# Feed-forward: GpSimd multiplies the gate by the norm factor, VectorE multiplies the up columns from PSUM into the slot

## The chip, the cores and the metric
The kernel runs on the 8 cores of one Trainium2 chip. Each core has five engines that run their own queues: TensorE (PE in the profile, its weight loads PEld), VectorE (DVE), ScalarE (ACT), GpSimd (POOL) and SyncE (SP). Matmul results stand in PSUM, 8 banks of 128 x 512 float32, which GpSimd doesn't read here; everything else stands in SBUF. The metric is the device time of the slowest core, in microseconds. The cores don't talk to each other: each has half of one prompt sequence and 16 sample sequences.

## The reference
One layer: mixer, cross-attention, then a feed-forward with a causal three-tap convolution on the gate. The change is in the feed-forward. `hn` is the RMS-normed row: the row times its gain times one factor per token, 1/sqrt(mean square).

```python
def causal_conv(u, prev, w):
    full = jnp.concatenate([prev.astype(u.dtype), u], axis=1)
    y = sum(w[i] * full[:, i:i + t] for i in range(CONV_WIDTH))
    return y, full[:, -(CONV_WIDTH - 1):]

def conv_ffn(hn, prev, w_g, w_u, c_w, c_b, w_d):
    gc, new_prev = causal_conv(hn @ w_g, prev, c_w)
    return (jax.nn.silu(gc + c_b) * (hn @ w_u)) @ w_d, new_prev
```

D_MODEL is 2048 and D_FF 5632. The token factor is the same for all 2048 inputs of a token, so it can be multiplied in behind the matmuls.

## The kernel before
Each core holds 1092 token columns (64 of samples, 4 of overlap, 1024 of the prompt) with features on the 128 partitions. The 5632 feed-forward features are 44 units of 128, `fc` 0 to 43. For a unit TensorE makes the gate columns (`g`, 16 x 3 matmuls) and then the up columns (`u`, 16 x 3 matmuls), each into one of two PSUM sets, `pa` and `pb`, of three banks; the two sets alternate, and `claim` (called by `pe_unit`) makes TensorE wait until the set's former tile is free. In the trace shown below `g` goes to pb and `u` to pa. The token factor stands in `rstdf` (float32, 128 x 1092). Units below `JOIN` (21) work on columns 64 to 1091, in two DVE instructions (686 and 342 columns); later units on all 1092, in one.

What the engines do for a unit, each in its own queue:

- DVE, `dve_fgu`: `gs` = g x `rstdf` from PSUM (`by_rstd`, which frees g's set), a small multiply on 4 overlap columns, two taps of the convolution added into `cc` (SCALAR_TENSOR_TENSOR on SBUF), then `ub` = u x `rstdf` from PSUM, which frees u's set. For fc 0 `ub` is made right behind `gs`.
- ACT, `act_fgu`: the last tap and the bias into `cc`, and after DVE's taps `cc` = silu(`cc`).
- POOL, in `pool_after`: first `pool_load`, which issues the weight loads that this unit's slabs let in (each waits for TensorE to be done with an old slab, here mostly with this same unit's), then `aslot(fc)` = `ub` x `cc` in bfloat16, the operand of the down matmuls.

`gs`, `cc` and `ub` are single buffers. The fixed list `AFTER_MIX` gives the order of all work behind the mixer, and each engine walks it: `('fgu', fc)` is a unit, `('d', gi, dm)` a down tile (group `gi` of 4 or 8 units, output block `dm` 0 to 15). DVE adds a down tile from PSUM into `RH` (`dve_d`). Groups end with units 3, 11, 19, 27, 35 and 43; the 16 down tiles of a group stand one unit later, behind fgu 4, 12, 20 and 28, and those of the fifth group behind fgu 43. The first down tile goes into pb, the second into pa, the set of the up columns before it. Steps of the samples (`sK`, `sX`, `sW`, `ag`, `a0`, `a1`, `a2` and others) stand between. `pe_last` makes the down tiles of the last group.

Of the kernel before, what the change touches and what calls it, by code (L numbers as in the profile page):

```python
# [6 lines left out]
F32 = mybir.dt.float32  # L7
# [4 lines left out]
MUL, ADD = ALU.mult, ALU.add  # L12
# [3 lines left out]
NT = 1092  # L16
# [27 lines left out]
JOIN = 21  # L44
# [11 lines left out]
class Count:  # L56
# [9 lines left out]
    def up(self, name, *steps):  # L66
        by = 16 if name in DMA_SEMS else 1
        self.n[name] += by
        for s in steps:
            assert s not in self.done, s  # L70
            self.done[s] = (name, self.n[name])
        return self.sem[name], by

    def at(self, *step):
        if not self.seen:
            return self.sem['const'], 1
        name, value = self.seen[step]
        return self.sem[name], value
# [208 lines left out]
def build():  # L287
    plan = write_program({})[1]
    nc, again = write_program(plan)
    assert again == plan  # L290
    return nc


def write_program(plan):
# [4 lines left out]
    up, at = cnt.up, cnt.at  # L299
    pe, act, dve, pool, sp = nc.tensor, nc.scalar, nc.vector, nc.gpsimd, nc.sync  # L300
# [73 lines left out]
    Eo = Xo + 8192  # L374
# [20 lines left out]
    SETS = [pa, pb]  # L395
# [3 lines left out]
    def t3(t, c=3):  # L399
        return t.rearrange("p (c t) -> p c t", c=c)  # L400
# [72 lines left out]
    rstdf, accf, gtl, pcg = Fz["rstdf"], Fz["accf"], Fz["gtl"], Fz["pcg"]  # L473
    sqf = [place_at("sqf%d" % i, [128, NT], F32, o) for i, o in enumerate([Eo, Eo + 4384, Eo + 8768, Zo])]
    gs = place_at("gs", [128, NT], F32, Eo)
    cc = place_at("cc", [128, NT], F32, Eo + 4384)
    ub = place_at("ub", [128, NT], F32, Eo + 8768)
    sq2 = [place_at("sq2%d" % i, [128, 512], F32, Eo + 2048 * i) for i in range(4)]
    acce = place_at("acce", [128, NT], F32, Eo + 8768)
    asm = place_at("asm", [128, 20, 64], BF16, Eo + 13152)  # L480
# [81 lines left out]
    bank = {}  # L562
# [556 lines left out]
    def aslot(fc):  # L1119
        return RB[:, fc % 9 if fc < 28 else (fc - 27) % 16, :]  # L1120
# [654 lines left out]
    def TT(out, a, b, op):  # L1775
        return dve.tensor_tensor(out=out, in0=a, in1=b, op=op)  # L1776

    def TS(out, a, s, op=MUL):
        return dve.tensor_scalar(out=out, in0=a, scalar1=s, scalar2=None, op0=op)  # L1779

    def STT(out, a, s, b, op0, op1):
        return dve.scalar_tensor_tensor(out=out, in0=a, scalar=s, in1=b, op0=op0, op1=op1)  # L1782
# [490 lines left out]
        else:  # L2273
            TT(asm[:, f0:f0 + n, :], ub4[:, 0:n, :], cc4[:, 0:n, :], MUL).then_inc(*up('dve_smp', ('as', b)))

    def by_rstd(out, s, lo, *steps):
        if lo:
            TT(out[:, 64:750].rearrange("p (c t) -> p c t", c=2), SETS[s][:, 0:2, 0:343], rstdf[:, 64:750].rearrange("p (c t) -> p c t", c=2), MUL)
            i_ = TT(out[:, 750:NT], SETS[s][:, 2, 0:342], rstdf[:, 750:NT], MUL)
        else:  # L2280
            i_ = TT(t3(out[:, :]), SETS[s][:, :, 0:364], t3(rstdf[:, :]), MUL)
        i_.then_inc(*up('dve_ffn', *steps))

    def dve_fgu(fc):
        lo = 64 if fc < JOIN else 0
        if fc == 0:
            dve.wait_ge(*at('rstdf', 2))
            dve.wait_ge(*at('pcg'))
        if fc == JOIN:
            dve.wait_ge(*at('rstds'))  # L2290
        dve.wait_ge(*at('g', fc))
        if fc > 0:
            dve.wait_ge(*at('fcv', fc - 1))
            dve.wait_ge(*at('cc0', fc - 1))
        by_rstd(gs, bank['g', fc] // 3, lo, ('gs', fc), ('free', 'g', fc))
        s = bank['u', fc] // 3
        if fc == 0:
            dve.wait_ge(*at('u', 0))
            by_rstd(ub, s, lo, ('ub', 0), ('free', 'u', 0))
        dve.wait_ge(*at('gs', fc))  # L2300
        TS(gs[:, 64:68], gs[:, 64:68], ovm[:, 0:1]).then_inc(*up('dve_ffn', ('gs2', fc)))
        if lo:
            dve.wait_ge(*at('cc0', fc))
            STT(cc[:, 65:NT], gs[:, 64:NT - 1], fcw[:, 1, fc:fc + 1], cc[:, 65:NT], MUL, ADD).then_inc(*up('dve_ffn', ('fcv', fc, 'a')))
            dve.wait_ge(*at('fcv', fc, 'a'))
            STT(cc[:, 66:NT], gs[:, 64:NT - 2], fcw[:, 0, fc:fc + 1], cc[:, 66:NT], MUL, ADD).then_inc(*up('dve_ffn', ('fcv', fc)))
        else:
            dve_taps(cc, gs, fcw, fc, pcg[:, fc, :].rearrange("p (s r) -> p s r", s=16), 'dve_ffn', 'fcv', ('cc0', fc))
# [86 lines left out]
    def pool_load(upto):  # L2395

        done = order.index(index[upto]) + 1 if order else -1
        while next_slab[0] < len(places) and places[next_slab[0]][3] <= done:
            pool_slab()

    def pool_slab():
        i = next_slab[0]
        next_slab[0] += 1
        r, x, after = places[i][0:3] if places else (0, 0, 0)
        if after >= 0:
            pool.wait_ge(*at('used', after))
        pool.dma_start(out=slab_flat(i), in_=slabs[i][1]).then_inc(*up('slab%d' % (i % NSLAB), ('slab', i)))  # L2407
# [49 lines left out]
    def pool_after():  # L2457
        for j in range(8):
            pool_load(('out', j))
        pool.wait_ge(*at('o_conv'))  # L2460
        pool.wait_ge(*at('ogs', 14))
        pool.wait_ge(*at('ogs', 15))
        pool.wait_ge(*at('go', 8))
        pool.wait_ge(*at('h1', KC - 1))
        pool.memset(qpad[:, :, :], 0.0)
        pool.memset(qov[:, :, :], 0.0)
        pool.memset(PTs[:, :, :], 0.0).then_inc(*up('pool_att', ('zeros',)))
        for ev in AFTER_MIX:
            of = SLABS_OF(ev)
            if ev[0] == 'd':  # L2470
                nb = 32 // (FG[ev[1]][1] - FG[ev[1]][0])
                of = [('fd', fd_at[ev[1]] + ev[2] // nb)] if ev[2] % nb == nb - 1 else []
            for key in of:
                pool_load(key)
            if ev[0] == 'fgu':
                fc = ev[1]
                lo = 64 if fc < JOIN else 0
                pool.wait_ge(*at('ub', fc))
                pool.wait_ge(*at('cc', fc))
                pool.tensor_tensor(out=aslot(fc)[:, lo:NT], in0=ub[:, lo:NT], in1=cc[:, lo:NT], op=MUL).then_inc(*up('pool_ffn', ('aslot', fc)))  # L2480
# [266 lines left out]
```

## Time and profile before

| | |
|---|---|
| time, median of 3 runs | 1946.84 us (1945.94 to 2204.68) |
| profiled execution: its time | 1950.5 us |
| its slowest core: span, mean TensorE clock | 1949.4 us, 0.987 |
| spans of all cores | 1939.8 to 1949.4 us |
| PE busy | 1868.6 us (96%) |
| DVE busy | 902.3 us (46%) |
| ACT busy | 505.4 us (26%) |
| POOL busy | 327.3 us (17%) |

The 1950.5 us are the time of the profiled execution; the span of 1949.4 us runs from the first to the last instruction on its slowest core, core 3. All rows are of that core. A row of the timeline gives start, duration, engine, line, what is written and read with its shape, how many merged instructions, and in brackets how long the engine stood idle before and what ended that. "L591" is the matmul helper, "L1776" the helper of every DVE tensor_tensor, "L1782" that of the taps, "L2407" a weight load issued by POOL. A tile's name loses its number: `s_RB` is here an `aslot`.

### The profile page before, as it was taken

The page shows a single profiled execution, that of the slowest core. Times are in us where ns is not written, and L with a number is a line of the kernel's source. Part 1 is how long each engine was busy: PE and PEld are TensorE (multiplying, and loading weights), DVE is VectorE, ACT ScalarE, POOL GpSimd, SP SyncE. Part 2 cuts the span into 40 slices and gives each one's busy share as a digit, 9 for nine tenths or more (in the row PEclk, how much of TensorE's full clock was granted, in tenths as well). Part 3 has the DMA queues.
Part 4 walks back from the last instruction along what each step waited for, and adds up shares of the span by engine and source line. Part 5 has one row for each costly group of instructions (what it writes and reads, how often), then busy time and mean ns, then how long its engine had stood idle before and what let it go on. Part 6 is the DMA issues. An engine that isn't in the chain of part 4 may idle for free.

```text
span 1949.4 us, 35534 instructions; the slowest of 8 cores (1939.8 to 1949.4 us)
## 1 busy us (share of the span) xinstructions
PE 1868.6 (96%) x14252; PEld 1212.9 (62%) x14252; DVE 902.3 (46%) x1425; ACT 505.4 (26%) x802; POOL 327.3 (17%) x378
## 2 busy tenths in 40 slices
PE   5799999999999999989999999999999999999995
PEld 3566766677666664544666666666666666666654
DVE  3674345455433334437363343434445345544347
ACT  4564332233103232246212101210121022211043
POOL 1000000211200010000212211220122012222047
PEclk9899999999999999999999999999999999999998
DMA  8855499987868479898688889789777778778715
GB/s 223 205 134 95 104 204 226 179 156 144 156 129 215 89 133 173 142 171 152 126 135 143 155 148 153 139 145 159 140 135 136 132 131 152 133 134 152 138 24 185
DMA packets 59906, 288.66 MB, mean 148 GB/s; under 512 B 6448, under 2 KB 13152, under 8 KB 37600
## 3 DMA queue, kind: packets, MB, share of 16 engines
q0 software_dynamic: 37680, 225.67, 67.6%
q1 hardware_dynamic: 19760, 56.51, 9.1%
q10 hardware_dynamic: 2304, 4.20, 0.6%
q8 instruction: 116, 1.90, 0.4%
q14 instruction: 46, 0.38, 0.1%
HBM read 489.06 MB, written 22.96 MB: 263 GB/s over the span
## 4 chain that ended last, share of the span: by engine, by line
PE 86%; DMA 6%; DVE 4%; issue 2%; ACT 1%; POOL 0%; DVEq 0%; SPq 0%; ACTq 0%; POOLq 0%
PE pa L591 46%; PE pb L591 34%; PE pc L591 3%; DMA s_stg<-x_all 3%; PE pd L591 2%; DMA s_ws<-w_fgu 2%; DMA s_ws<-w_conv 1%; DMA s_ws<-cache_mem_k 1%; DVE s_RH L1782 1%; DVE s_accf L1776 1%; DVE s_t L1782 1%; DMA s_ws<-w_xm 1%; DVE s_acc L1776 0%; DVE s_RH L1776 0%; ACT s_t L1480 0%
## 5 line engine op out<-in xcount | busy, mean ns | idle before, releaser
L591 PE MATMUL pa<-s_RA,s_ws 128*128 128x364 bf16 (+3 forms) x3872 | 596.0, 311 | 6.4 <-DVE s_ostg L1776 3.8
L591 PEld LDWEIGHTS pa<-s_RA,s_ws 128*128 128x128 bf16 x3872 | 365.3, 97 | 211.5 <-issue 12.3
L591 PE MATMUL pb<-s_RA,s_ws 128*128 128x364 bf16 (+3 forms) x2432 | 366.7, 308 | 5.3 <-DMA s_ws<-w_fgu 3.6
L591 PEld LDWEIGHTS pb<-s_RA,s_ws 128*128 128x128 bf16 x2432 | 225.6, 97 | 130.6 <-issue 10.8
L591 PE MATMUL pb<-s_RB,s_ws 128*128 128x364 bf16 (+4 forms) x1440 | 230.9, 315 | 3.1 <-DVE s_RH L1776 1.6
L591 PE MATMUL pa<-s_RB,s_ws 128*128 128x364 bf16 (+4 forms) x1440 | 229.9, 314 | 3.4 <-DVE s_RH L1776 3.4
L591 PEld LDWEIGHTS pa<-s_RB,s_ws 128*128 128x128 bf16 x1440 | 139.5, 97 | 82.7 <-issue 4.0
L591 PEld LDWEIGHTS pb<-s_RB,s_ws 128*128 128x128 bf16 x1440 | 138.6, 97 | 83.4 <-issue 7.0
L1776 DVE TENSOR_TENSOR s_gs<-pb,s_rstdf 128x686 f32<-128x686 f32 (+1 forms) x65 | 57.0, 903 | 260.6 <-PE pb L591 255.7
L1782 DVE SCALAR_TENSOR_TENSOR s_cc<-s_gs,s_cf,s_cc 128x1026 f32<-128x1026 f32 (+3 forms) x176 | 139.8, 833 | 70.4 <-ACT s_cc L1691 67.6
L1776 DVE TENSOR_TENSOR s_RH<-pb,s_RH 128x686 f32<-128x686 f32 (+5 forms) x114 | 94.8, 849 | 133.7 <-PE pb L591 133.7
L1776 DVE TENSOR_TENSOR s_RH<-pa,s_RH 128x686 f32<-128x686 f32 (+4 forms) x112 | 94.4, 861 | 119.2 <-PE pa L591 119.2
L2480 POOL TENSOR_TENSOR s_RB<-s_ub,s_cc 128x1092 bf16<-128x1092 f32 (+1 forms) x44 | 106.7, 2426 | 35.7 <-DVE s_ub L1776 23.8
L2407 POOL DMA_DIRECT2D s_ws<-w_fgu x65 | 35.4, 545 | 457.3 <-PE pa L591 415.3
L1694 ACT ACTIVATE s_cc<-s_cc 128x1092 f32<-128x1092 f32 (+1 forms) x44 | 47.9, 1090 | 131.8 <-DVE s_cc L1782 131.8
L1776 DVE TENSOR_TENSOR s_ub<-pa,s_rstdf 128x686 f32<-128x686 f32 (+1 forms) x65 | 56.9, 903 | 34.2 <-PE pa L591 34.2
L1776 DVE TENSOR_TENSOR s_t<-pa,s_rstd 128x364 f32<-128x364 f32 x72 | 38.2, 534 | 67.2 <-PE pa L591 63.5
L591 PE MATMUL pa<-s_memTt,s_ws 128*128 128x256 bf16 x512 | 58.5, 273 | 0.0
L1691 ACT ACTIVATE s_cc<-s_gs,s_cf 128x1092 f32<-128x1092 f32 (+1 forms) x44 | 56.1, 1274 | 8.5 <-DVE s_gs L1779 6.5
L1687 ACT COPY s_gtl<-s_gs 128x2 f32<-128x2 f32 x44 | 8.4, 190 | 186.9 <-DVE s_gs L1776 186.9
L2407 POOL DMA_DIRECT2D s_ws<-w_fd x32 | 17.6, 550 | 217.2 <-PE pa L591 216.0
L591 PEld LDWEIGHTS pa<-s_memTt,s_ws 128*128 128x128 bf16 x512 | 49.8, 98 | 6.5
(386 smaller groups left out, 1859.1 us busy)
## 6 DMA issues: line engine op xcount, KB each, us to landing
s_ws<-w_fgu POOLq DMA_DIRECT2D x65, 1024.0 KB, 9.7
s_ws<-w_fd POOLq DMA_DIRECT2D x32, 1024.0 KB, 9.9
s_ws<-w_xo POOLq DMA_DIRECT2D x16, 1024.0 KB, 15.2
s_ws<-cache_mem_k POOLq DMA_DIRECT2D x16, 1024.0 KB, 13.0
s_ws<-cache_mem_v POOLq DMA_DIRECT2D x16, 1024.0 KB, 11.2
s_ws<-w_conv POOLq DMA_DIRECT2D x24, 512.0 KB, 7.3
s_RH<-x_all SPq DMA_DIRECT2D x16, 546.0 KB, 15.4
s_s0b<-state_gla SPq DMA_DIRECT2D x16, 512.0 KB, 6.7
```

The source lines that it names most:

```text
L591: return pe.matmul(out, lhsT=lhsT, rhs=rhs, start=first, stop=last, skip_group_check=True)
L1687: act.copy(out=gtl[:, fc, 32:34], in_=gs[:, NT - 2:NT]).then_inc(*up('act_ffn', ('gtl', fc)))
L1691: act.activation(out=cc[:, lo:NT], in_=gs[:, lo:NT], func=AF.Identity, scale=fcw[:, 2, fc:fc + 1], bias=fcb[:, fc:fc + 1]).then_inc(*up('a ...
L1694: act.activation(out=cc[:, lo:NT], in_=cc[:, lo:NT], func=AF.Silu).then_inc(*up('act_ffn', ('cc', fc)))
L1776: return dve.tensor_tensor(out=out, in0=a, in1=b, op=op)
L1782: return dve.scalar_tensor_tensor(out=out, in0=a, scalar=s, in1=b, op0=op0, op1=op1)
L2407: pool.dma_start(out=slab_flat(i), in_=slabs[i][1]).then_inc(*up('slab%d' % (i % NSLAB), ('slab', i)))
L2480: pool.tensor_tensor(out=aslot(fc)[:, lo:NT], in0=ub[:, lo:NT], in1=cc[:, lo:NT], op=MUL).then_inc(*up('pool_ffn', ('aslot', fc)))
```

## The change
`by_rstd` becomes `by_row`, which takes the row to multiply by. `gs` is made as before. POOL now multiplies `cc` by `rstdf` in place, in float32, as soon as ScalarE's silu is done (step `cr`), and DVE multiplies the up columns in PSUM by `cc` straight into `aslot(fc)`. The buffer `ub` is gone. DVE's up multiply waits for `u` and for `cr`; for fc 0 it moves behind the taps, where it stands for all other units.

```diff
-    ub = place_at("ub", [128, NT], F32, Eo + 8768)
...
-    def by_rstd(out, s, lo, *steps):
+    def by_row(out, s, lo, row, *steps):
         if lo:
-            TT(out[:, 64:750].rearrange("p (c t) -> p c t", c=2), SETS[s][:, 0:2, 0:343], rstdf[:, 64:750].rearrange("p (c t) -> p c t", c=2), MUL)
-            i_ = TT(out[:, 750:NT], SETS[s][:, 2, 0:342], rstdf[:, 750:NT], MUL)
+            TT(out[:, 64:750].rearrange("p (c t) -> p c t", c=2), SETS[s][:, 0:2, 0:343], row[:, 64:750].rearrange("p (c t) -> p c t", c=2), MUL)
+            i_ = TT(out[:, 750:NT], SETS[s][:, 2, 0:342], row[:, 750:NT], MUL)
         else:
-            i_ = TT(t3(out[:, :]), SETS[s][:, :, 0:364], t3(rstdf[:, :]), MUL)
+            i_ = TT(t3(out[:, :]), SETS[s][:, :, 0:364], t3(row[:, :]), MUL)
         i_.then_inc(*up('dve_ffn', *steps))
...
-        by_rstd(gs, bank['g', fc] // 3, lo, ('gs', fc), ('free', 'g', fc))
+        by_row(gs, bank['g', fc] // 3, lo, rstdf, ('gs', fc), ('free', 'g', fc))
         s = bank['u', fc] // 3
-        if fc == 0:
-            dve.wait_ge(*at('u', 0))
-            by_rstd(ub, s, lo, ('ub', 0), ('free', 'u', 0))
...
-        if fc > 0:
-            dve.wait_ge(*at('u', fc))
-            dve.wait_ge(*at('aslot', fc - 1))
-            by_rstd(ub, s, lo, ('ub', fc), ('free', 'u', fc))
+        dve.wait_ge(*at('u', fc))
+        dve.wait_ge(*at('cr', fc))
+        by_row(aslot(fc), s, lo, cc, ('aslot', fc), ('free', 'u', fc))
...
-                pool.wait_ge(*at('ub', fc))
+                if fc == JOIN:
+                    pool.wait_ge(*at('rstds'))
                 pool.wait_ge(*at('cc', fc))
-                pool.tensor_tensor(out=aslot(fc)[:, lo:NT], in0=ub[:, lo:NT], in1=cc[:, lo:NT], op=MUL).then_inc(*up('pool_ffn', ('aslot', fc)))
+                pool.tensor_tensor(out=cc[:, lo:NT], in0=cc[:, lo:NT], in1=rstdf[:, lo:NT], op=MUL).then_inc(*up('pool_ffn', ('cr', fc)))
```

DVE's queue at unit 0 and the start of unit 1, before:

```order
L1776 TENSOR_TENSOR s_gs<-pb,s_rstdf 128x342
L1776 TENSOR_TENSOR s_ub<-pa,s_rstdf 128x686
L1776 TENSOR_TENSOR s_ub<-pa,s_rstdf 128x342
L1779 TENSOR_SCALAR s_gs<-s_gs,s_cf 128x4
L1782 SCALAR_TENSOR_TENSOR s_cc<-s_gs,s_cf,s_cc 128x1027
L1782 SCALAR_TENSOR_TENSOR s_cc<-s_gs,s_cf,s_cc 128x1026
L1776 TENSOR_TENSOR s_gs<-pb,s_rstdf 128x686
```

The same place in the changed kernel:

```order
L1775 TENSOR_TENSOR s_gs<-pb,s_rstdf 128x342
L1778 TENSOR_SCALAR s_gs<-s_gs,s_cf 128x4
L1781 SCALAR_TENSOR_TENSOR s_cc<-s_gs,s_cf,s_cc 128x1027
L1781 SCALAR_TENSOR_TENSOR s_cc<-s_gs,s_cf,s_cc 128x1026
L1775 TENSOR_TENSOR s_RB<-pa,s_cc 128x686
L1775 TENSOR_TENSOR s_RB<-pa,s_cc 128x342
L1775 TENSOR_TENSOR s_gs<-pb,s_rstdf 128x686
```

The read of pa moved from in front of the taps to behind them, and it reads `cc`.

DVE's queue at the first handover from units to down tiles (end of unit 4, the softmax step `sX` of a sample head, down tiles 0 and 1), in the changed kernel; before, its first two rows write `s_ub` and read `s_rstdf`, and the order is the same:

```order
L1775 TENSOR_TENSOR s_RB<-pa,s_cc 128x686
L1775 TENSOR_TENSOR s_RB<-pa,s_cc 128x342
L2223 TENSOR_REDUCE s_stat<-pc 128x1
L2149 RECIPROCAL s_stat<-s_stat 128x1
L1778 TENSOR_SCALAR s_Ps<-s_Ps,s_stat 128x256
L1775 TENSOR_TENSOR s_RH<-pb,s_RH 128x686
L1775 TENSOR_TENSOR s_RH<-pb,s_RH 128x342
L1775 TENSOR_TENSOR s_RH<-pa,s_RH 128x686
```

Nothing moved there but the operands: the softmax step and the adds of the down tiles stand behind an instruction that now waits for POOL.

POOL's queue there (units 3 and 4), in the changed kernel; before, the rows of L2476 were L2480 with `s_RB<-s_ub,s_cc`, in the same places among the loads:

```order
L2402 DMA s_ws<-w_fd 128x4096
L2476 TENSOR_TENSOR s_cc<-s_cc,s_rstdf 128x1028
L2402 DMA s_ws<-w_xo 128x4096
L2402 DMA s_ws<-w_fd 128x4096
L2476 TENSOR_TENSOR s_cc<-s_cc,s_rstdf 128x1028
L2402 DMA s_ws<-w_xo 128x4096
```

POOL's multiply still stands behind the load of its own unit. The queues of TensorE, ScalarE and SyncE hold the same instructions in the same order as before.

## Rows read from the trace of the kernel before

**Rows 1.** The page, busy time: engine, busy us (share of the span), instructions.

```profile
PE 1868.6 (96%) x14252; PEld 1212.9 (62%) x14252; DVE 902.3 (46%) x1425; ACT 505.4 (26%) x802; POOL 327.3 (17%) x378
```

**Rows 2.** Timeline of unit 14, columns as in the profile section above.

```profile
1221.45 1.06 ACT L1694 ACTIVATE s_cc<-s_cc 128x1028 f32<-128x1028 f32 x1 [2.88 <-DVE s_cc L1782]
...
1222.85 0.53 POOL L2407 DMA_DIRECT2D s_ws<-w_fgu  x1 [10.85 <-PE pa L591]
1223.98 2.35 POOL L2480 TENSOR_TENSOR s_RB<-s_ub,s_cc 128x1028 bf16<-128x1028 f32 x1 [0.61 <-DVE s_ub L1776]
...
1229.80 7.16 PE L591 MATMUL pa<-s_RA,s_ws 128*128 128x343 bf16 x48
```

**Rows 3.** Groups of POOL by form: busy us, mean ns, idle before.

```profile
L2480 POOL TENSOR_TENSOR s_RB<-s_ub,s_cc 128x1028 bf16<-128x1028 f32 x21 | 49.4, 2354 | 20.9 <-ACT s_cc L1694 10.7 <-DVE s_ub L1776 10.2
...
L2490 POOL TENSOR_TENSOR s_RH<-s_RH,s_rstdf 128x420 f32<-128x420 f32 x12 | 15.1, 1276 | 0.0
```

**Rows 4.** Groups of DVE by form, PSUM times SBUF, 364 columns.

```profile
L1776 DVE TENSOR_TENSOR s_t<-pa,s_rstd 128x364 f32<-128x364 f32 x72 | 38.2, 534 | 67.2 <-PE pa L591 63.5 <-POOL s_RB L2455 1.7 <-PE pd L591 1.6
...
L1776 DVE TENSOR_TENSOR s_kt<-pa,s_scr 128x364 bf16<-128x364 f32 x3 | 1.5, 531 | 2.3 <-ACT s_scr L1307 2.3
```

**Rows 5.** Timeline of units 0 and 1.

```profile
918.14 1.29 DVE L1776 TENSOR_TENSOR s_gs<-pb,s_rstdf 128x686 f32<-128x686 f32 x2 [4.83 <-DMA s_pcg<-cache_ffn]
...
920.55 0.22 DVE L1779 TENSOR_SCALAR s_gs<-s_gs,s_cf 128x4 f32<-128x4 f32 x1
...
926.57 7.16 PE L591 MATMUL pa<-s_RA,s_ws 128*128 128x343 bf16 x48
...
927.49 2.36 POOL L2480 TENSOR_TENSOR s_RB<-s_ub,s_cc 128x1028 bf16<-128x1028 f32 x1 [8.56 <-ACT s_cc L1694]
...
928.38 1.49 DVE L1779 TENSOR_SCALAR s_gs<-s_gs,s_cf 128x4 f32<-128x4 f32 x1
```

**Rows 6.** Timeline of the first handover, unit 4 to the down tiles.

```profile
978.12 1.29 DVE L1776 TENSOR_TENSOR s_ub<-pa,s_rstdf 128x686 f32<-128x686 f32 x2 [1.12 <-PE pa L591]
...
978.49 0.53 POOL L2407 DMA_DIRECT2D s_ws<-w_fd  x1 [10.63 <-PE pa L591]
...
980.18 1.91 PE L591 MATMUL pa<-s_RB,s_ws 128*128 128x343 bf16 x12
...
982.31 1.29 DVE L1776 TENSOR_TENSOR s_RH<-pb,s_RH 128x686 f32<-128x686 f32 x2
...
983.74 1.91 PE L591 MATMUL pb<-s_RB,s_ws 128*128 128x343 bf16 x12 [1.64 <-DVE s_RH L1776]
```

**Rows 7.** Timeline of the second handover, unit 12 to the down tiles.

```profile
1130.95 2.36 POOL L2480 TENSOR_TENSOR s_RB<-s_ub,s_cc 128x1028 bf16<-128x1028 f32 x1 [0.61 <-ACT s_cc L1694]
...
1133.66 3.66 PE L591 MATMUL pa<-s_RB,s_ws 128*128 128x343 bf16 x24
```

**Rows 8.** Timeline of the third handover, unit 20 to the down tiles.

```profile
1311.89 0.53 POOL L2407 DMA_DIRECT2D s_ws<-w_fd  x1 [10.52 <-PE pa L591]
1312.86 3.66 PE L591 MATMUL pb<-s_RB,s_ws 128*128 128x343 bf16 x24 [0.97 <-DVE s_ub L1776]
...
1316.36 2.94 PE L591 MATMUL pa<-s_RB,s_ws 128*128 128x343 bf16 x19
```

**Rows 9.** Timeline of the last handover, unit 43 to the down tiles.

```profile
1798.23 0.53 POOL L2407 DMA_DIRECT2D s_ws<-w_fd  x1 [11.57 <-PE pa L591]
...
1799.37 2.49 POOL L2480 TENSOR_TENSOR s_RB<-s_ub,s_cc 128x1092 bf16<-128x1092 f32 x1 [0.61 <-DVE s_ub L1776]
...
1802.16 3.86 PE L591 MATMUL pa<-s_RB,s_ws 128*128 128x364 bf16 x24
```

**Rows 10.** PE behind the two DMA waits.

```profile
1056.25 7.16 PE L591 MATMUL pb<-s_RA,s_ws 128*128 128x343 bf16 x48 [1.57 <-DMA s_ws<-w_fgu]
...
1191.58 8.84 PE L591 MATMUL pb<-s_RA,s_ws 128*128 128x343 bf16 x48 [2.03 <-DMA s_ws<-w_fgu]
```

**Rows 11.** A stretch: us, POOL busy, granted TensorE clock, DMA share, GB/s.

```profile
1192.00:1200.00 8.00, 0.00 (x0) 0.79 1.00 163
```

## The prediction
> **What bounds the kernel now.** I read the page's busy times first: TensorE is busy 96% of the span, nothing else is above half [rows 1]. So a change on DVE, ACT and POOL can cost or give time only where TensorE waits for them or for a load. Then the waits of TensorE over the feed-forward: the longest are two waits for a load, 1.57 and 2.03 us [rows 10], and the down tile behind the first softmax step, 1.64 us [rows 6]. The rest of the 900 us is matmuls back to back. Last the timeline, at three kinds of place: a unit in the middle, unit 0, and each handover from units to down tiles. The question at each is: when does DVE give back the PSUM set of the up columns, and when does TensorE want it?
>
> **A unit in the middle: hidden.** In unit 14 silu ends at 1221.45 + 1.06 = 1222.51, and TensorE ends `u` about then; POOL issues the next load from 1222.85 to 1223.38 and starts its multiply at 1223.98, because it waits for `ub`, 0.61 us behind the load; TensorE wants pa again at 1229.80 [rows 2]. After the change POOL has nothing to wait for behind its load, so it can start at 1223.38, 0.6 us earlier. How long a float32 in-place multiply takes there the trace does not show. The same operation with bfloat16 out takes 2.35 us for 1028 columns; the nearest float32 one takes 1276 ns for 420 columns, 3.04 ns a column, which gives 3.1 us, while VectorE is busy [rows 3]. I take 2.35 us, since both read the same two float32 rows of the same shape, and keep 3.1 us as the upper end. Then DVE's multiply: PSUM times SBUF takes 534 ns with float32 out and 531 ns with bfloat16 out [rows 4], so it keeps the 1.29 us of `ub` [rows 6]. For the step from POOL to DVE I take 0.1 us (no row has it; the nearest is the next one), and 0.14 from DVE to TensorE (the down tile add ends at 982.31 + 1.29 = 983.60 and the matmul starts at 983.74 [rows 6]). So pa is free at 1223.38 + 2.35 + 0.1 + 1.29 + 0.14 = 1227.26, instead of about 1223.9. TensorE wants it at 1229.80: 2.5 us of cover are left. 38 of the 44 units are of this kind and cost nothing. What is queued behind DVE's waiting multiply is the next `gs` (wanted only when the next `g` ends, 7 us later) and small steps of the samples, all wanted a unit later. The cover ends if the multiply of POOL takes 2.5 us more than I take.
>
> **Unit 0: 3.8 us.** Here `ub` stood ahead of the taps, so u's set was free at once. Now it is freed at the end of the whole chain. The chain itself starts earlier: `gs` ends at 918.14 + 1.29 = 919.43, the small multiply can follow after 0.1 at 919.54 and not at 920.55, and everything behind it, POOL's start too, moves 1.01 earlier: 927.49 to 926.48 [rows 5]. POOL ends at 928.84, DVE runs from 928.94 to 930.23, and the up matmuls of unit 1 start at 930.37 and not at 926.57 [rows 5]: **+3.8 us**. Unit 1 then catches up, since its own chain has 7.2 us of matmuls to hide behind.
>
> **The five handovers.** Behind units 4, 12, 20, 28 and 43 the next claimer of pa is not an up tile 7 us away but the second down tile, behind one down tile of 1.9 or 3.7 us and a short sample step.
>
> - Unit 4: POOL's load ends at 979.02, POOL's multiply at 981.37, DVE's runs from 981.47 to 982.76, against an end of `ub` at 978.12 + 1.29 = 979.41 [rows 6]: DVE is 3.35 us later. Behind it in its queue stand the softmax step and the adds of the down tiles; down tile 2 already waited for them (1.64 us), so the whole 3.35 passes to TensorE, in two pieces (before down tile 1, which started at 980.18, and before tile 2, at 983.74) [rows 6]: **+3.35**.
> - Unit 12: POOL is late anyway, since ScalarE loads its silu table first; it starts at 1130.95 as before and ends at 1133.31, DVE ends at 1134.70, TensorE can start at 1134.84 and wanted 1133.66 [rows 7]: **+1.18**.
> - Unit 20: load ends 1312.42, POOL 1314.78, DVE 1316.17, TensorE 1316.31, against 1316.36 [rows 8]: **0**. The cover is a late load of down weights, 0.97 us, which the row puts down to `ub` although `ub` frees nothing that this tile needs.
> - Unit 43: load ends 1798.76, POOL (2.49) 1801.25, DVE (1.30) 1802.65, TensorE 1802.79 against 1802.16 [rows 9]: **+0.63**. Unit 28 has the same six rows to within 0.01 us: **+0.63**.
>
> That is 3.8 + 3.35 + 1.18 + 0.63 + 0.63 = 9.6 us of waits.
>
> **Loads.** POOL's load behind its multiply goes out up to 0.6 us earlier (units where `ub` came last). One of the two waits for a load, 1.57 us [rows 10], was for a load that stood behind such a multiply: **-0.6** (0 to -0.6). The other hangs on a load without a multiply in front of it and stays.
>
> **The clock.** Behind the wait of 2.03 us the 48 matmuls took 8.84 us where they took 7.16 behind the wait of 1.57 [rows 10], and the stretch there has a granted clock of 0.79 [rows 11], that is, part of it at 1.2 GHz and not 2.4: one such fall costs 1.68 us. The new wait of 3.8 us is longer than that one; I count one fall, **+1.7**. At unit 4 two waits of about 2.6 us stand close together, but a slow down tile 1 would be hidden, as DVE is what tile 2 waits for: half of one, **+0.8**. The shorter waits get none, as the one of 1.57 us had none. The Trainium skill, TensorE: Matmul & The Clock Gate, Part 1, says that an idle TensorE falls back to half its clock and has to be busy again before it gets the full one; this speaks against any change that makes new gaps, and the trace agrees with the 1.68 us behind a gap of 2.03. By the page alone each new gap long enough would be paid twice.
>
> **Lost collisions.** While POOL multiplies, DVE's small SBUF operations stand still: the 4-column multiply of unit 1 took 1.49 us and not 0.22, ending with POOL's [rows 5]. After the change DVE is waiting for `cr` while POOL works, so nothing is blocked. It brings nothing here, since that chain is hidden: 0.
>
> **Sum.** 9.6 - 0.6 + 1.7 + 0.8 = 11.5 us. Made against the profiled execution, 1950.5 + 11.5 = 1962.0; that execution lies 3.7 us above the median of the runs, so the forecast for the median is 1946.84 + 11.5 = **1958.3 us**, 0.6% slower.
>
> **The rivals.**
>
> - *Hidden after all.* The clock doesn't fall, and the two DMA waits of 3.6 us and the one of 0.97 take up part of the new waits, since a load that TensorE reaches later is already there. For it: those waits stand behind the first handovers. Against: between them the DMA queue runs with gaps, so a load is issued when TensorE is done with an old slab, and moves with it. Bounds: 9.6 - 0.6 - 4.6 = +4.4 if all of it is taken up, 1951; if also the handovers cost half of what I say, 1948 to 1949. Chance 0.13.
> - *Faster.* Loads go out earlier and DVE is no longer blocked, and the DMA waits with their clock fall go: 3.6 + 1.7 = -5.3, and the new waits don't come: 1941.5. It decides only if POOL's multiply starts so early that DVE finds `cr` done at the end of `u`, that is before 1222.5 - 2.35 = 1220.1 in unit 14; silu ends at 1222.51 [rows 2]. Chance 0.02.
> - *Every unit waits.* POOL's multiply becomes the bound. It needs more than 2.35 + 2.5 = 4.9 us; each us above costs 42 us, so at 5.8 us it is +39 + 11, 1997. Against it: 3.1 us is the worst that a row gives [rows 3]. Chance 0.04.
> - *More clock falls.* Each handover with a wait loses 1.7 more and unit 4 a whole one: 11.5 + 3 x 1.7 + 0.9 = 17.5, 1964.3. For it: when the clock falls is not fixed by the wait alone. Chance 0.11.
> - The forecast: 0.70.
>
> **Range.** The forecast's low end has no clock fall and the load waits gone: 9.6 - 4.6 = +5.0, less 5 x 0.24 = 1.2 if the steps between engines cost nothing: +3.8, 1950.6. Its high end: POOL starts as late as now (4 x 0.6 = 2.4) and takes 3.1 us (5 x 0.75 = 3.8), and half a fall more (0.8): 11.5 + 7.0 = 18.5, 1965.3. I give 1950 to 1966; this takes in the clock rival and leaves out most of the others.
> Within 2% (about what a measurement can tell from no change) is 1908 to 1986: all cases but part of "every unit waits" and what I have not thought of. Faster 0.01, same 0.95, slower 0.04.
>
> **What would show it.** POOL's multiply in `cc` should take 2.3 to 2.5 us and start right behind its load; DVE should stand in front of the up multiply for about 3 us in every unit, waiting for POOL; TensorE should show waits for DVE's `s_RB` before unit 1's up columns (3.8 us) and at the handovers of units 4, 12, 28 and 43, and none in between. TensorE's matmul time outside clock falls should not change. Wrong would be: waits in middle units (POOL slower than 4.9 us), no wait at unit 1, or a POOL multiply that starts 0.6 us behind its load as now.

## The result, and the profile after
| | |
|---|---|
| time, median of 4 runs | 1962.87 us (1959.84 to 1964.92) |
| ratio to the kernel before | 1.0076, 95% interval 1.006 to 1.0092 |
| profiled execution: its time | 1959.84 us (before 1950.5) |
| its slowest core: span, mean TensorE clock | core 0, 1958.8 us, 0.985 |
| spans of all cores | 1947.9 to 1958.8 us, mean 1952.7 (before 1944.6) |

The changed kernel is 0.76% slower: 14.8 us on 1946.84, by the interval 11.7 to 17.9 (the medians of the two tables lie 16.0 us apart). The forecast was +11.5. The ratio and its interval leave out executions in which the cores of a die ran at a lower granted clock, such as the one of 2204.68 us before. The two profiled executions lie 9.3 us apart: of the four runs of the changed kernel the profiled one was the fastest, and the profiled one of before is longer than both runs of 1945.94 and 1946.84 us, so the traces explain some 9 to 10 us of the difference and not all 14.8.

The page of the changed kernel: its first lines, and the two groups that the change made (columns: busy us, mean ns of one, idle before and what ended it).

```profile
span 1958.8 us, 35468 instructions; the slowest of 8 cores (1947.9 to 1958.8 us)
...
PE 1873.6 (96%) x14228; PEld 1214.8 (62%) x14252; DVE 889.2 (45%) x1425; ACT 504.7 (26%) x802; POOL 327.3 (17%) x378
...
L1775 DVE TENSOR_TENSOR s_RB<-pa,s_cc 128x686 bf16<-128x686 f32 (+1 forms) x65 | 56.9, 903 | 196.4 <-POOL s_cc L2476 196.4
...
L2476 POOL TENSOR_TENSOR s_cc<-s_cc,s_rstdf 128x1092 f32<-128x1092 f32 (+1 forms) x44 | 107.3, 2438 | 12.1 <-ACT s_cc L1693 11.5
```

Against [rows 1] POOL's total is the same, DVE lost 13 us of busy time, and TensorE gained 5.0 us although it runs the same matmuls: most of that is time at half clock, as the rows below show. DVE now stands 196.4 us in front of the up multiply, waiting for POOL, 196.4 / 44 = 4.5 us in a unit, where the prediction named about 3.

The waits of TensorE in the feed-forward of the changed kernel, core 0, 905 to 1830 us (total us, times, longest):

```profile
PE pa L590 <- DVE s_RB L1775: 8.2, 5, 3.6
PE pb L590 <- DVE s_gs L1775: 2.5, 1, 2.5
PE pb L590 <- DMA s_ws<-w_fgu: 1.8, 2, 1.5
PE pb L590 <- DVE s_RH L1775: 1.5, 1, 1.5
```

196.4 us of DVE's waiting reach TensorE on this core in five places only, 8.2 us in all. The timeline of the same core shows which: unit 1, then the handovers behind units 4, 12, 28 and 43. Behind unit 20 stands a wait for a late load instead.

```profile
923.11 1.06 ACT L1693 ACTIVATE s_cc<-s_cc 128x1028 f32<-128x1028 f32 x1
924.32 2.34 POOL L2476 TENSOR_TENSOR s_cc<-s_cc,s_rstdf 128x1028 f32<-128x1028 f32 x1 [8.30 <-ACT s_cc L1693]
926.76 1.29 DVE L1775 TENSOR_TENSOR s_RB<-pa,s_cc 128x686 bf16<-128x686 f32 x2 [5.03 <-POOL s_cc L2476]
928.20 9.76 PE L590 MATMUL pa<-s_RA,s_ws 128*128 128x343 bf16 x48 [3.64 <-DVE s_RB L1775]
929.37 0.23 DVE L1778 TENSOR_SCALAR s_gs<-s_gs,s_cf 128x4 f32<-128x4 f32 x1
...
982.71 0.53 POOL L2402 DMA_DIRECT2D s_ws<-w_fd  x1 [10.93 <-ACT s_cc L1693]
983.26 2.36 POOL L2476 TENSOR_TENSOR s_cc<-s_cc,s_rstdf 128x1028 f32<-128x1028 f32 x1
985.72 1.29 DVE L1775 TENSOR_TENSOR s_RB<-pa,s_cc 128x686 bf16<-128x686 f32 x2 [4.51 <-POOL s_cc L2476]
987.16 2.69 PE L590 MATMUL pa<-s_RB,s_ws 128*128 128x343 bf16 x12 [2.59 <-DVE s_RB L1775]
991.35 3.59 PE L590 MATMUL pb<-s_RB,s_ws 128*128 128x343 bf16 x12 [1.49 <-DVE s_RH L1775]
...
1143.00 3.66 PE L590 MATMUL pa<-s_RB,s_ws 128*128 128x343 bf16 x24 [0.98 <-DVE s_RB L1775]
...
1319.98 3.66 PE L590 MATMUL pb<-s_RB,s_ws 128*128 128x343 bf16 x24 [0.72 <-DMA s_ws<-w_fd]
1323.71 3.66 PE L590 MATMUL pa<-s_RB,s_ws 128*128 128x343 bf16 x24
...
1510.31 3.86 PE L590 MATMUL pa<-s_RB,s_ws 128*128 128x364 bf16 x24 [0.51 <-DVE s_RB L1775]
...
1810.86 3.86 PE L590 MATMUL pa<-s_RB,s_ws 128*128 128x364 bf16 x24 [0.52 <-DVE s_RB L1775]
```

The first block answers to [rows 5]: the chain taps, silu, POOL, DVE stands whole in front of the up columns of unit 1, and the 48 matmuls behind it take 9.76 us and not 7.16. The second answers to [rows 6]: DVE's multiply ends at 987.01, 2.44 us behind the moment at which TensorE wants the set (987.16 - 2.59), where it ended 0.77 ahead of it before, and both down tiles behind it run slower than the 1.91 us of before. Behind the 0.72 us for a late load at unit 20 there is no wait, as in [rows 8]. That holds where a load is late: on five of the eight cores unit 20 is a sixth place, with 0.43 to 0.85 us. Core 1:

```profile
1315.06 3.66 PE L590 MATMUL pa<-s_RB,s_ws 128*128 128x343 bf16 x24 [0.85 <-DVE s_RB L1775]
```

That the stretch is at half clock is in its windows (us; busy time of PE, PEld, DVE, ACT, POOL with counts; granted clock; DMA share; GB/s):

```profile
926.00:930.00 4.00, 1.80 (x7) 0.99 (x8) 2.72 (x5) 0.45 (x2) 0.66 (x1) 0.59 0.01 2
930.00:934.00 4.00, 4.00 (x17) 2.08 (x16) 2.58 (x2) 1.12 (x2) 0.00 (x0) 0.56 0.00 0
934.00:938.00 4.00, 4.00 (x32) 2.54 (x33) 0.00 (x0) 0.93 (x1) 0.00 (x0) 1.00 0.00 0
```

Between 930 and 934 us TensorE is busy throughout at a granted clock of 0.56, most of it at 1.2 GHz, and does 17 matmuls; in the next 4 us, at 2.4 GHz, it does 32.

Unit 14, the middle unit of [rows 2], now looks like this:

```profile
1228.82 1.06 ACT L1693 ACTIVATE s_cc<-s_cc 128x1028 f32<-128x1028 f32 x1 [2.88 <-DVE s_cc L1781]
...
1230.22 0.53 POOL L2402 DMA_DIRECT2D s_ws<-w_fgu  x1 [11.45 <-ACT s_cc L1693]
1230.77 2.37 POOL L2476 TENSOR_TENSOR s_cc<-s_cc,s_rstdf 128x1028 f32<-128x1028 f32 x1
...
1233.24 1.29 DVE L1775 TENSOR_TENSOR s_RB<-pa,s_cc 128x686 bf16<-128x686 f32 x2 [4.51 <-POOL s_cc L2476]
...
1237.17 7.16 PE L590 MATMUL pa<-s_RA,s_ws 128*128 128x343 bf16 x48
```

POOL starts 0.02 us behind its load, DVE 0.10 behind POOL, and DVE is done at 1234.53; with 0.14 to TensorE that leaves 2.5 us until TensorE wants the set at 1237.17.

### The profile page after: what moved, and what is told of

Its sections match the earlier page's. It is cut to its first block, busy times and chain, and to the rows that moved or that the text cites. A ratio compares the mean times of both kernels' runs of the same rounds, so it can differ in the third digit from the quotient of the medians.

```text
span 1958.8 us, 35468 instructions; the slowest of 8 cores (1947.9 to 1958.8 us)
## 1 busy us (share of the span) xinstructions
PE 1873.6 (96%) x14228; PEld 1214.8 (62%) x14252; DVE 889.2 (45%) x1425; ACT 504.7 (26%) x802; POOL 327.3 (17%) x378
## 4 chain that ended last, share of the span: by engine, by line
PE 85%; DMA 7%; DVE 4%; issue 2%; ACT 1%; POOL 1%; DVEq 0%; SPq 0%; ACTq 0%; POOLq 0%
PE pa L590 46%; PE pb L590 33%; PE pc L590 3%; DMA s_stg<-x_all 2%; PE pd L590 2%; DMA s_ws<-w_fgu 1%; DMA s_ws<-w_conv 1%; DMA s_ws<-cache_mem_k 1%; DMA s_ws<-w_fd 1%; DVE s_RH L1781 1%; DVE s_accf L1775 1%; DMA s_ws<-w_xm 1%; DVE s_t L1781 1%; POOL s_cc L2476 1%; DVE s_acc L1775 0%
## 5 line engine op out<-in xcount | busy, mean ns | idle before, releaser
L1781 DVE SCALAR_TENSOR_TENSOR s_cc<-s_gs,s_cf,s_cc 128x1026 f32<-128x1026 f32 (+3 forms) x176 | 129.0, 771 | 70.1 <-ACT s_cc L1690 67.1
L1775 DVE TENSOR_TENSOR s_RB<-pa,s_cc 128x686 bf16<-128x686 f32 (+1 forms) x65 | 56.9, 903 | 196.4 <-POOL s_cc L2476 196.4
L2476 POOL TENSOR_TENSOR s_cc<-s_cc,s_rstdf 128x1092 f32<-128x1092 f32 (+1 forms) x44 | 107.3, 2438 | 12.1 <-ACT s_cc L1693 11.5
## 6 DMA issues: line engine op xcount, KB each, us to landing
s_RH<-x_all SPq DMA_DIRECT2D x16, 546.0 KB, 14.8
```

The costliest lines, as they stand in the source:

```text
L2476: pool.tensor_tensor(out=cc[:, lo:NT], in0=cc[:, lo:NT], in1=rstdf[:, lo:NT], op=MUL).then_inc(*up('pool_ffn', ('cr', fc)))
```

## Experiments
Ratios are to the kernel before, run on the same chip, with 95% intervals. A second measure comes from one profiled execution of each kernel: the time from DVE's first gate multiply (unit 0) to its last (unit 43), mean over the 8 cores. It leaves out all that lies outside the feed-forward, and the handover behind unit 43 too. Single executions differ: e3, with the same six waits as the changed kernel, lies 1.1 us from it, so a difference of 1 or 2 us in this column says little. With it stand TensorE's waits for `s_RB` in the feed-forward, unit 43's handover included, and for loads, mean of the cores.

| kernel | ratio | unit 0 to 43, us | waits for `s_RB` | waits for loads |
|---|---|---|---|---|
| before | 1 | 869.9 | none | 2.55 |
| after | 1.0076 | 879.5 | 8.69 | 1.61 |
| e1_unit0_old | 1.0038 | 876.0 | 4.86 | 2.64 |
| e2_edges_old | 0.9997 | 869.5 | 0 | 2.81 |
| e3_edges_new | 1.0062 | 880.6 | 8.40 | 2.75 |
| e4_load_behind | 1.0096 | 888.7 | 7.09 | 8.27 |
| e5_reorder_only | 0.9989 | 868.0 | none | 1.24 |
| e6_one_more | | 905.8 | 30.8 | 3.41 |
| e7_two_more | | 1018.4 | 126.7 | 2.08 |
| e8_before_trimmed | 0.9983 | 867.9 | none | 1.54 |
| e9_after_sx | 1.0065 | 881.0 | 8.32 | 2.86 |
| e10_e2_trimmed | 0.999 | 868.5 | 0 | 2.23 |

The kernels e1, e2, e3 and e10 keep both ways in the code and choose by unit: units in `NEW` are made the new way, the others the old way. Diffs are cut to the lines that matter, the cuts marked by `...`; the extra `ub` buffer and POOL's branch, which writes the slot in units made the old way, aren't shown.

**e1_unit0_old: unit 0 the old way, all others new.**

```diff
+NEW = tuple(range(1, 44))
...
+        if fc == 0 and fc not in NEW:
+            dve.wait_ge(*at('u', 0))
+            by_row(ub, s, lo, rstdf, ('ub', 0), ('free', 'u', 0))
...
+        if fc in NEW:
+            dve.wait_ge(*at('u', fc))
+            dve.wait_ge(*at('cr', fc))
+            by_row(aslot(fc), s, lo, cc, ('aslot', fc), ('free', 'u', fc))
+        elif fc > 0:
+            dve.wait_ge(*at('u', fc))
+            dve.wait_ge(*at('aslot', fc - 1))
+            by_row(ub, s, lo, rstdf, ('ub', fc), ('free', 'u', fc))
```

> The changed kernel with unit 0 alone made the old way (ub from PSUM ahead of the taps, GpSimd writes the slot). My theory (the cost sits at unit 1 and at the handovers): the wait of TensorE for unit 1's up columns (3.6 us) and the clock fall behind it (2.6 us in the trace of the changed kernel) go, the waits at the handovers stay; from 1.0076 to about 1.0045 of the kernel before. Rival (the cost is spread over all 44 units): the wait at unit 1 goes, but the time falls by no more than 1/44 of 15 us, and the ratio stays at 1.007.

Measured: 1.0038 (1.0024 to 1.0052). TensorE's waits in its feed-forward, core 0:

```profile
PE pa L592 <- DVE s_RB L1777: 4.6, 4, 2.6
```

The wait of 3.6 us at unit 1 is gone and the waits at the handovers stay; the up columns of unit 1 take 7.16 us on all cores again. Unit 0 alone is worth 879.5 - 876.0 = 3.5 us between the two single executions and half of the ratio in the runs, 7 us; the wait and the mean clock loss at unit 1 come to 3.64 + 1.45 = 5.1. The size is known no better than that. The theory of single places stands, the one of a cost spread over all units falls.

**e2_edges_old: units 0, 4, 12, 20, 28 and 43 the old way, the other 38 new.**

```diff
+NEW = tuple(f for f in range(44) if f not in (0, 4, 12, 20, 28, 43))
```

> The changed kernel with units 0, 4, 12, 20, 28 and 43 made the old way, the other 38 the new way. My theory: no new wait is left, ratio 1.000 (0.998 to 1.001), and 44 - 6 multiplies of VectorE still stand waiting for GpSimd without cost. Rival (spread): 38/44 of the 15 us stay, ratio 1.0066.

Measured: 0.9997 (0.9986 to 1.0008), no wait for `s_RB` on any core. 38 units in the new way neither cost nor bring anything that the interval, -2.7 to +1.6 us, would show.

**e3_edges_new: the complement, only those six units the new way.**

```diff
+NEW = (0, 4, 12, 20, 28, 43)
```

> The kernel before with only units 0, 4, 12, 20, 28 and 43 made the new way. My theory: these six carry the whole loss, ratio 1.0076 as for the full change. Rival (spread): 6/44 of it, ratio 1.001.

Measured: 1.0062 (1.0042 to 1.0082), and on core 2 the wait of the full change:

```profile
PE pa L592 <- DVE s_RB L1777: 8.2, 5, 3.6
```

Six units carry the slowdown: 1.0062 is 12 us, and its interval overlaps that of the full change. Together with e2 this settles where it comes from.

**e4_load_behind: in a unit POOL multiplies first and issues the load behind.**

```diff
-            for key in of:
-                pool_load(key)
+            if ev[0] != 'fgu':
+                for key in of:
+                    pool_load(key)
...
+                for key in of:
+                    pool_load(key)
```

> The changed kernel with GpSimd's multiply ahead of the weight load of its unit and not behind it. My theory: the multiply starts with the end of silu, some 0.9 us earlier in units below 21 and about 0.3 us in the later ones, so the handover waits shrink by that (unit 4: 3.35 to 2.5, unit 12: none, since ScalarE is late there), unit 1 stays; but each first load of a unit goes out 1.5 to 2 us later, and the waits for loads (about 2 to 4 us in all) can grow by that at each of the three places that have one. Ratio 1.0065 to 1.010. Rival (loads have slack enough): only the gain, 1.006.

Measured: 1.0096 (1.0078 to 1.0113). Waits and two rows of the timeline of its slowest core, core 5:

```profile
PE pb L590 <- DMA s_ws<-w_fgu: 8.5, 5, 4.4
PE pa L590 <- DVE s_RB L1775: 7.1, 5, 3.6
```

```profile
988.93 1.91 PE L590 MATMUL pa<-s_RB,s_ws 128*128 128x343 bf16 x12 [1.84 <-DVE s_RB L1775]
...
1070.14 8.47 PE L590 MATMUL pb<-s_RA,s_ws 128*128 128x343 bf16 x48 [4.42 <-DMA s_ws<-w_fgu]
```

The handover gains what it should (1.84 us and not 2.59), but waits for loads rise from 1.61 to 8.27 us, one of them 4.42 us with a slow tile behind it. Two waits of 3.2 us, on cores 4 and 7, are counted with the loads although the view puts them down to `s_RB`: they stand in front of gate columns (pb) at 1060.57 and 1058.56 us, where cores 0 and 3 wait for a load. Core 4:

```profile
PE pb L590 <- DVE s_RB L1775: 3.2, 1, 3.2
```

A load that goes out 2 us later costs more than the chain gains: loads have no slack there.

**e5_reorder_only: the kernel before, with unit 0's `ub` moved behind the taps and nothing else.**

```diff
-        if fc == 0:
-            dve.wait_ge(*at('u', 0))
-            by_rstd(ub, s, lo, ('ub', 0), ('free', 'u', 0))
...
-        if fc > 0:
+        if True:
             dve.wait_ge(*at('u', fc))
-            dve.wait_ge(*at('aslot', fc - 1))
+            if fc > 0:
+                dve.wait_ge(*at('aslot', fc - 1))
```

> The kernel before with one move: for unit 0, VectorE's multiply of the up columns stands behind the taps, as in all other units and as the change puts it; GpSimd still writes the slot. My theory (what costs at unit 1 is that u's set waits for silu and GpSimd, not the order in VectorE's queue): the taps end at about 923.9, the multiply 1.3 later, before unit 1 wants pa at 926.6: no wait, no clock fall, ratio 1.000. Rival (the move in the queue is the cost): a wait at unit 1's up columns and about 1.003.

Measured: 0.9989 (0.9962 to 1.0015). On core 0 TensorE starts the up columns of unit 1 without a wait and at full clock:

```profile
921.86 1.28 DVE L1776 TENSOR_TENSOR s_ub<-pa,s_rstdf 128x686 f32<-128x686 f32 x2
...
924.52 2.36 POOL L2478 TENSOR_TENSOR s_RB<-s_ub,s_cc 128x1028 bf16<-128x1028 f32 x1 [8.29 <-ACT s_cc L1694]
924.61 7.16 PE L591 MATMUL pa<-s_RA,s_ws 128*128 128x343 bf16 x48
```

The move behind the taps is free: `ub` is done at 923.14, before TensorE wants the set. The 3.64 us come from waiting for silu and POOL, not from the place in DVE's queue.

**e6_one_more and e7_two_more: the changed kernel with one or two extra POOL multiplies per unit** ahead of the one that counts (their output is read by nobody; the diff is of e6, e7 has `range(2)`), to measure the cover of the middle units.

```diff
+                for n_ in range(1):
+                    if n_ or fc:
+                        pool.wait_ge(*at('px', fc, n_ - 1) if n_ else at('px', fc - 1, 0))
+                    pool.tensor_tensor(out=ub[:, lo:NT], in0=cc[:, lo:NT], in1=rstdf[:, lo:NT], op=MUL).then_inc(*up('pool_ffn', ('px', fc, n_)))
                 pool.tensor_tensor(out=cc[:, lo:NT], in0=cc[:, lo:NT], in1=rstdf[:, lo:NT], op=MUL).then_inc(*up('pool_ffn', ('cr', fc)))
```

> The changed kernel with one more GpSimd multiply of the same size (into the place where ub stood, result unused) ahead of the real one in each of the 44 units: cr comes 2.4 us later. My theory (2.5 us of cover in a middle unit, none at the edges): still no wait of TensorE for VectorE in the middle units, while the waits at unit 1, 4, 12, 20, 28 and 43 each grow by 2.4 us and one or two more bring a clock fall; loads behind the multiply go out 2.4 us later and their waits grow; in all +16 to +24 us over the changed kernel, 1.016 to 1.020. Rival (the middle units already cost something): the same 2.4 us shows in each of 43 units, +100 us, 1.06.

> As the run before, with two more multiplies, so that cr comes 4.7 us later. My theory: now the cover is used up, and each middle unit waits about 2.2 us (units below 21) or 1.9 us (later ones) for VectorE's multiply of the up columns, some 78 us, with 28 us at the six edges and the loads on top: +105 to +125 us over the changed kernel, 1.06 to 1.075. If the cover were much larger than 2.5 us, this run would show no waits in the middle, 1.025.

Measured, one time each beside a before of 1948.79 us: 1988.25 and 2104.55 us, ratios of 1.020 and 1.080 without an interval. Waits of TensorE on core 0, first of e6, then of e7, and then a stretch of e7's timeline:

```profile
PE pa L591 <- DVE s_RB L1776: 30.1, 12, 5.9
```

```profile
PE pa L591 <- DVE s_RB L1776: 124.5, 43, 8.4
```

```profile
1060.47 8.84 PE L591 MATMUL pa<-s_RA,s_ws 128*128 128x343 bf16 x48 [3.10 <-DVE s_RB L1776]
...
1070.40 4.87 POOL L2480 TENSOR_TENSOR s_ub<-s_cc,s_rstdf 128x1028 f32<-128x1028 f32 x2
1075.23 2.36 POOL L2481 TENSOR_TENSOR s_cc<-s_cc,s_rstdf 128x1028 f32<-128x1028 f32 x1
...
1079.13 7.16 PE L591 MATMUL pa<-s_RA,s_ws 128*128 128x343 bf16 x48 [2.17 <-DVE s_RB L1776]
```

In e6 the multiply that counts ends 2.35 us later; on core 0 23.8 of its 30.1 us stand at unit 1 and the handovers already known, and six of the middle units wait, 6.3 us in all, where my theory had none. In e7 nearly every unit waits, mostly 2.1 to 2.2 us below unit 21 and 1.9 us above, as I expected. In the stretch shown the two extra multiplies put the third 1075.23 - 1070.40 = 4.83 us later and TensorE waits 2.17, which makes 2.7 us of cover in this unit, where unit 14 of the changed kernel had 2.5. Against the changed kernel e7 is 139 us slower in the second column of the table and not 105 to 125 as expected: waits for `s_RB` grew by 118.0, TensorE's busy time by 25.5. From e6 to e7 that column grows by 112.6 us and the waits by 95.9; TensorE's busy time in the same stretch grows by 20.5 us, matmuls at half clock behind waits, as in the row of 8.84 us, while some of the waits for loads go.

**e8_before_trimmed: two waits of the kernel before taken out of the way**, as a candidate: the softmax step goes behind down tiles 0 and 1, and unit 0 no longer waits for the cached gate rows, which only units from `JOIN` on read.

```diff
+AFTER_MIX.remove(('sX', 1))
+AFTER_MIX.insert(AFTER_MIX.index(('d', 0, 1)) + 1, ('sX', 1))
...
-            dve.wait_ge(*at('pcg'))
         if fc == JOIN:
+            dve.wait_ge(*at('pcg'))
```

> The kernel before with two waits taken from TensorE, to see if those it already had can be had back: the wait of VectorE for the cached gate rows moves from unit 0 to unit 21, the first that reads them, and the softmax step of sample head 1 moves behind down tiles 0 and 1 of the first group. My theory: the wait at unit 1's gate columns falls from 1.7 to 1.2 us or less, the 1.64 us at down tile 2 go, the load waits stay: -2 to -3 us, 0.9985 to 0.999. Rival: the time moves into the waits for loads that follow, ratio 1.000.

Measured: 0.9983 (0.9955 to 1.0011), which doesn't settle whether it helps, though its middle is what I expected. The wait of 1.64 us of [rows 6] went, but 0.93 us of it came back a tile later.

**e9_after_sx: the same move of the softmax step in the changed kernel.**

```diff
+AFTER_MIX.remove(('sX', 1))
+AFTER_MIX.insert(AFTER_MIX.index(('d', 0, 1)) + 1, ('sX', 1))
```

> The changed kernel with the softmax step of sample head 1 moved behind down tiles 0 and 1 of the first group, so that only VectorE's waiting multiply stands ahead of the adds. In the changed kernel the first handover has two waits of TensorE, 2.6 us before down tile 1 and 1.5 us before down tile 2, and matmuls at half clock behind them. My theory (a clock fall is not a fixed price per wait, but comes where waits stand close together or are long): the first wait stays 2.6 us, the second goes, and with it most of the clock fall there; unit 1 keeps its 3.6 us and its fall: mean time between unit 0's and unit 43's gate multiply 3 us shorter than in the changed kernel, ratio to the kernel before 1.006. Rival (any wait of 2.6 us brings the fall): the fall stays, 1.5 us shorter, 1.007.

Measured: 1.0065 (1.0049 to 1.008), no better than the changed kernel by its interval, and 881.0 us against 879.5 in the traces. Core 3:

```profile
981.61 3.56 PE L592 MATMUL pa<-s_RB,s_ws 128*128 128x343 bf16 x12 [2.59 <-DVE s_RB L1777]
984.99 1.92 PE L592 MATMUL pb<-s_RB,s_ws 128*128 128x343 bf16 x12
...
990.90 1.91 PE L592 MATMUL pb<-s_RB,s_ws 128*128 128x343 bf16 x12 [0.93 <-DVE s_RH L1777]
```

The second wait goes, but the slow tile behind the first one (3.56 us and not 1.91) is no longer hidden behind DVE and now counts, and 0.93 us appears later. The ratio can't tell my theory from its rival, the trace can: down tile 1 is slow on all eight cores, so the fall stays, as the rival said. But the stretch isn't shorter by 1.5 us either. My expectation fell.

**e10_e2_trimmed: e2 with the two edits of e8.**

> The best of both: 38 middle units the new way, units 0, 4, 12, 20, 28 and 43 the old way, the softmax step behind down tiles 0 and 1, and the wait for the cached gate rows at unit 21. My theory: the same as the trimmed kernel before, since the new way is hidden in the middle and brings nothing: 0.998 (0.997 to 0.9995). Rival (loads that go out 0.6 us earlier behind GpSimd's multiply shorten the waits for loads by 1 to 2 us): 0.997.

Measured: 0.999 (0.998 to 0.9999), a tenth of a per cent faster than before. The traces give 868.5 us against 867.9 for e8, which has the old way in all units, so what little there is fits the trims and gives no sign of a gain from the change.

## Where the prediction held, and the step that failed
The step that failed is the term for the clock: 2.5 us for the core that sets the time, where that core lost 4.3 in its trace. The waits and their places held, with the exceptions below.

- **POOL's float32 multiply** was to take 2.35 us (3.1 at worst): 2.366 us on the mean of 21, 2.503 for 1092 columns. The row of the same shape in [rows 3] was the right one to go by, the nearer type was not.

```profile
L2476 POOL TENSOR_TENSOR s_cc<-s_cc,s_rstdf 128x1028 f32<-128x1028 f32 x21 | 49.7, 2366 | 10.2 <-ACT s_cc L1693 10.0
```

- **The middle units** were to be hidden with 2.5 us to spare: no wait in them, 2.5 us of room in unit 14, e2 finds no cost in them, and e7 measures 2.7 us where it can be read. Six of them wait in e6, 0.4 to 2.1 us, so there it was narrower than 2.35 us. This is 38 of 44 units, so it decided that the change stays inside 2%.
- **Unit 0** was to cost 3.8 us of wait: 3.63 to 3.65 on the eight cores. e1 takes it away. e5 shows that its cause is the wait for `cr`.
- **Handovers.** Unit 4 was to cost 3.35 in two pieces. From the moment TensorE wanted down tile 1 to the start of tile 2 it took 991.35 - 984.57 = 6.78 us, before 983.74 - 980.18 = 3.56: +3.22. Units 12, 28 and 43 were to cost 1.18, 0.63 and 0.63: 0.98, 0.51 and 0.52. Unit 20 was to cost nothing, by the one core that was read, which had a late load there: so it was on the three cores that had such a load in full, but the other five waited 0.43 to 0.85 us, 0.5 on the mean of the eight. In all 8.9 us on core 0 and not 9.6; each was taken 0.1 to 0.2 too long.
- **Loads** were to give 0.6 us back. From before to after their waits went from 2.55 to 1.61 us on the mean of the cores, but that isn't the term confirmed: e2 and e9, whose middle units issue as early, have 2.81 and 2.86, and e5, which issues as before, has 1.24. The spread between executions is wider than the term. Nor is the split sharp: 0.42 us of waits that the view puts down to `s_ub` in the kernel before are left out of the 2.55, though by the reading of [rows 8] they are late loads too.
- **The mis-sized term is the clock.** "I count one fall, +1.7" at unit 1 and "half of one, +0.8" at unit 4 was 2.5 us for the core that sets the time. That core, core 0, paid 9.76 - 7.16 = 2.60 at unit 1 and 3.59 - 1.91 = 1.68 at unit 4, 4.3 us. The 1.68 us of [rows 10] is one draw from a spread, and the term took it for the size of each fall. Over the mean of the cores the term holds: 1.45 at unit 1, and 1.68 on three of eight cores at unit 4, 0.63, together 2.1. But the time is that of the slowest core, which tends to be one that lost more. The reason given for unit 4, that a slow down tile 1 is hidden, was right: it was slow on all eight cores and cost none of them time there; what counted on three was a slow tile 2.

The Trainium skill, TensorE: Matmul & The Clock Gate, Part 1, was used for the direction, that a gap is paid again in clock. The trace agrees on six of the eight cores: 2.60 us behind the gap of 3.64 on core 0, none on cores 2 and 5.

Put together for the mean of the cores: waits rose by 6.65 us (`s_RB` 8.69, loads 2.55 to 1.61, `s_RH` 1.87 to 1.04, and small ones), half-clock time from 0.85 to 8.1 us, which costs half of that difference, 3.6. TensorE's busy time from unit 0 to 43 grew by as much, 863.7 to 867.4 us; the slow down tiles that are hidden behind DVE are in it, and the fall of `s_RH` takes them off again. That is 10.3 us against the 9.6 in the table, whose window ends ahead of unit 43's handover. The forecast of 11.5 lies just below the interval's lower end of 11.7.

For the rest up to 14.8 us there are two leads, neither of them a proof. The runs without a profile list the granted clock of every core; (1 - clock) x span, an estimate of the time lost that also counts half-clock time in which nothing waited for TensorE, is 30.4 us for the slowest core over the four runs (25.7 for the mean of the cores), 25.3 for that of the profiled execution before, and 24.1 to 25.4 for that of the kernel before beside the experiments: some 5 us more, not 2.5. And e3 and e9, which have all six waits and 15 or 16 runs of the kernel before beside them, where the main comparison has only a few, give 1.0062 and 1.0065, 12 to 13 us, so part of the 14.8 may be the few runs. How the missing 2 to 5 us split between the two stays open.

Of the rivals, "every unit waits" needed a POOL multiply of over 4.9 us, and e7 shows what it would be like. "Hidden after all" fell: the clock did fall and the feed-forward grew by 9.6 us. That the new waits take up a microsecond of the waits for loads isn't excluded: e3, with all of them, has 2.75 us against 2.55 before, the changed kernel 1.61. "More clock falls" was wrong in its place: none of the handovers with 0.5 to 1 us of wait lost clock, unit 1 and unit 4 lost more. That its +17.5 lies as near the measured 14.8 as the forecast does is luck.

## What to carry to other kernels
An elementwise step may move across engines for free only if the PSUM set it frees isn't the one wanted next: look for the places where the consumer changes, the first unit and each handover, since a chain that is covered by a whole tile elsewhere stands bare there. In this kernel 6 of 44 units held all of the cost that could be measured. A new wait of TensorE of 2 to 4 us, as here, is to be priced with what the matmuls behind it lose in clock, with the spread and not with one example, and a change that lengthens such a chain should come with one that keeps the first unit on its old way, as e1 does at half the loss; here the change brings nothing even then, as e2 shows.

## What the runs showed of the hardware
**The same wait costs a different clock each time.** Durations over the 8 cores, one profiled execution each:

| matmuls (at full clock) | wait before | kernel | us on cores 0 to 7 |
|---|---|---|---|
| 48, unit 1 (7.16) | 3.64 | after | 9.76, 9.98, 7.16, 8.50, 8.64, 7.16, 8.81, 8.84 |
| 48, unit 1 (7.16) | 3.64 | e3 | 8.83, 9.85, 8.49, 10.05, 8.72, 8.56, 8.54, 7.16 |
| 12, down tile 1 (1.91) | 2.59 | after | 2.69, 2.46, 3.44, 3.40, 3.47, 3.52, 3.56, 2.61 |
| 12, down tile 1 (1.91) | 1.84 | e4 | 1.91 on all |

Behind one and the same wait the loss runs from 0 to 2.9 us, and 13 of these 16 cores paid at unit 1. The row of the changed kernel's core 2, to be read beside that of core 0 at 928.20 above:

```profile
926.91 7.16 PE L590 MATMUL pa<-s_RA,s_ws 128*128 128x343 bf16 x48 [3.64 <-DVE s_RB L1775]
```

The core that loses nothing and the one that loses 2.60 us waited equally long for the same instruction.

**Waits of 2 to 2.6 us can already bring a fall, and longer ones may bring none.** In e5 a wait of 2.45 us before the gate columns of unit 1 cost nothing on core 0 (7.16 us), one of 2.60 did on core 5; in e9 one of 3.13 us at that place cost nothing on core 2. In e4 down tile 2 waited 2.27 us on all cores: on one it took 1.91 us, on the others 2.45 to 3.54, and where it was only partly slow the next tile took the rest (3.10 us on core 5). First the row of e5, core 5, then that of e4, core 5:

```profile
916.16 8.83 PE L591 MATMUL pb<-s_RA,s_ws 128*128 128x343 bf16 x48 [2.60 <-DVE s_gs L1776]
```

```profile
993.11 2.45 PE L590 MATMUL pb<-s_RB,s_ws 128*128 128x343 bf16 x12 [2.27 <-DVE s_RH L1775]
```

The first wait is one the kernel before has too, behind unit 0's gate multiply, so part of the clock loss was there already.

**DVE's small steps ran faster when POOL wasn't multiplying beside them.** The 4-column multiply that took 1.49 us in [rows 5] takes 0.23 (the row at 929.37 above), and the taps' group went from 833 to 771 ns of mean, which is most of DVE's lost 13 us. Compare the 48-column step of e3, where 38 units still multiply the old way:

```profile
L1783 DVE SCALAR_TENSOR_TENSOR s_cc<-s_gs,s_cf,s_cc 128x48 f32<-128x48 f32 x44 | 20.3, 461 | 0.0
```

with the same in the changed kernel:

```profile
L1781 DVE SCALAR_TENSOR_TENSOR s_cc<-s_gs,s_cf,s_cc 128x48 f32<-128x48 f32 x44 | 11.5, 262 | 0.0
```

None of it reached TensorE, as forecast, since all of it lies beside matmuls.
